# Neighbourhood attention: values and sums of a head pair as column tiles in a bank each, one copy of each at a unit's end

### Which function is being tuned?

```python
s_win = einsum('brqhd,brkwhd->bhrqkw', qg, kb) * scale + bias
s_win = where(col_ok, s_win, NEG_INF)
s_ctx = einsum('brqhd,bchd->bhrqc', qg, kc) * scale
p = softmax(concatenate([s_win, s_ctx], axis=-1), axis=-1)
o = einsum('bhrqk,brkhd->brqhd', p_win, vb) + einsum('bhrqc,bchd->brqhd', p_ctx, vc)
y = concatenate([y_c, y_d], axis=-1) * silu(z)      # y_d is o
```

### What was edited?

The values of the two heads become 64-column operands that go to the two partition halves of bank 4. The 64 columns that hold 2.0 become an operand of their own, and the sums of the two heads go to the two halves of bank 5. A piece has four matmuls instead of two. At a unit's end ScalarE makes one copy of 128 partitions (outputs) and VectorE one (sums); the reciprocal no longer waits for ScalarE, and the wait for ScalarE's copy moves to `finish`.

```diff
--- before.py
+++ after.py
@@ -1490,8 +1490,11 @@
                 q0 = (i0 - 4 * G) * 128
                 last = p == LASTP and c == len(pack) - 1
                 for h in range(2):
-                    m = pe.matmul(bank(4 + h)[:, q0:q0 + ni * 128], VA[:, j, hg, 64 * h:64 * h + 128], PT[n % 3][:, h, o * 128:(o + ni) * 128],
-                                  start=(p == 0), stop=last, skip_group_check=True)
+                    pe.matmul(bank(4)[64 * h:64 * (h + 1), q0:q0 + ni * 128], VA[:, j, hg, 128 * h:128 * h + 64],
+                              PT[n % 3][:, h, o * 128:(o + ni) * 128], start=(p == 0), stop=last, skip_group_check=True)
+                for h in range(2):
+                    m = pe.matmul(bank(5)[64 * h:64 * (h + 1), q0:q0 + ni * 128], VA[:, j, hg, 64:128],
+                                  PT[n % 3][:, h, o * 128:(o + ni) * 128], start=(p == 0), stop=last, skip_group_check=True)
             m.then_inc(np_pe, 1)
 
         for f in range(9):
@@ -1536,8 +1539,7 @@
             act.wait_ge(np_pe, (LASTP + 1) * (u + 1))
             if u > 0:
                 act.wait_ge(no_n, u)
-            act.activation(NO[0:64], bank(4)[0:64], AF.Copy)
-            act.activation(ND[0:64], bank(4)[64:128], AF.Copy).then_inc(no_a, 1)
+            act.activation(NO, bank(4), AF.Copy).then_inc(no_a, 1)
 
         act.preload_act_table_set('exp_and_others')
         bias_exp(0)
@@ -1585,15 +1587,14 @@
             dve.wait_ge(np_pe, (LASTP + 1) * (u + 1))
             if u > 0:
                 dve.wait_ge(no_n, u)
-            dve.tensor_copy(ND[64:128], bank(5)[0:64])
-            dve.tensor_copy(NO[64:128], bank(5)[64:128]).then_inc(no_d, 1)
+            dve.tensor_copy(ND, bank(5)).then_inc(no_d, 1)
             dve.wait_ge(no_d, u + 1)
-            dve.wait_ge(no_a, u + 1)
             dve.reciprocal(ND, ND).then_inc(no_r, 1)
 
         def finish(u):
             hg, G = u // 4, u % 4
             dve.wait_ge(no_r, u + 1)
+            dve.wait_ge(no_a, u + 1)
             dve.wait_ge(nz_d, u + 1)
             dve.tensor_tensor(NSZ[u % 2], NSZ[u % 2], ND, op=ALU.mult).then_inc(no_g, 1)
             dve.wait_ge(no_g, u + 1)
```

### What does the profiler show before the change?

How to read it: one execution, slowest core, us unless ns; L and a number is a source line. 1 busy time by engine, 2 the same in 40 slices (tenths; PEclk the granted TensorE clock), 3 DMA queues, 4 the chain that set the end, 5 groups by cost and what they waited for, 6 DMA issues and landing times.

```text
span 1328.8 us, 18379 instructions; the slowest of 8 cores (1317.7 to 1328.8 us)
## 1 busy us (share of the span) xinstructions
PE 1061.4 (80%) x5972; PEld 402.5 (30%) x5972; DVE 683.0 (51%) x894; ACT 695.8 (52%) x900; POOL 90.7 (7%) x138
## 2 busy tenths in 40 slices
PE   5676686679998988989887865699698888877773
PEld 1232233342222222222333432244243333322321
DVE  0446756552324232231577766352514777676676
ACT  2253543459686867989654542222135676755121
POOL 3101011000000000000011112100100000000001
PEclk9798897889898998999998888699999999887897
DMA  9985244072131154000033334520520303020465
GB/s 173 188 182 96 54 107 64 1 120 52 32 75 43 41 98 110 19 1 1 1 111 95 96 95 114 140 24 0 72 24 1 35 14 57 1 32 1 141 191 190
DMA packets 57289, 96.07 MB, mean 72 GB/s; under 512 B 17383, under 2 KB 37319, under 8 KB 56813
## 3 DMA queue, kind: packets, MB, share of 16 engines
q0 software_dynamic: 36608, 32.18, 17.3%
q1 hardware_dynamic: 20590, 62.72, 15.6%
HBM read 100.53 MB, written 16.81 MB: 88 GB/s over the span
## 4 chain that ended last, share of the span: by engine, by line
PE 45%; DVE 23%; issue 11%; DMA 10%; ACT 8%; POOL 1%; DVEq 1%; ACTq 0%; SPq 0%; POOLq 0%
PE PS L717 7%; PE PS L706 7%; DMA XTB<-x 5%; PE PS L722 4%; PE PS L1463 4%; PE PS L738 3%; PE PS L1493 3%; ACT ARENA L1551 2%; DVE ARENA L772 2%; PE PS L1215 2%; PE PS L1223 2%; PE PS L1442 2%; PE PS L1475 2%; DVE ARENA L1027 2%; PE PS L370 1%
## 5 line engine op out<-in xcount | busy, mean ns | idle before, releaser
L760 ACT ACTIVATE ARENA<-PS 128x1024 bf16<-128x1024 f32 (+1 forms) x296 | 279.5, 1037 | 63.4 <-PE PS L706 61.1
L1551 ACT ACTIVATE ARENA<-PS 128x1024 bf16<-128x1024 f32 (+1 forms) x112 | 108.2, 993 | 72.4 <-PE PS L1475 71.8
L717 PE MATMUL PS<-ARENA 128*64 128x512 bf16 (+1 forms) x592 | 122.9, 412 | 8.6 <-DVE YT L774 8.4
L706 PE MATMUL PS<-ARENA 64*128 64x512 bf16 (+1 forms) x592 | 118.8, 395 | 8.4 <-DVE ARENA L654 7.3
L722 PE MATMUL PS<-ARENA 128*64 128x512 bf16 (+1 forms) x592 | 116.0, 388 | 2.6 <-DVE ARENA L770 2.4
L1463 PE MATMUL PS<-HT,W 128*128 128x512 bf16 (+1 forms) x416 | 100.9, 391 | 0.2 <-ACT ARENA L1528 0.2
L1493 PE MATMUL PS<-ARENA 128*128 128x512 bf16 (+3 forms) x288 | 73.7, 364 | 32.2 <-DVE ARENA L1611 31.3
L770 DVE COPY ARENA<-PS 128x512 f32<-128x512 f32 (+1 forms) x20 | 12.7, 637 | 136.3 <-PE PS L722 136.0
L886 PE MATMUL PS<-ARENA,YT 128*128 128x512 bf16 x288 | 81.9, 449 | 0.0
L1116 PE MATMUL PS<-W,YT 128*128 128x512 bf16 x256 | 62.4, 405 | 21.4 <-DVE ARENA L1138 14.3
L706 PEld LDWEIGHTS PS<-ARENA 64*128 64x128 bf16 x592 | 31.1, 93 | 131.1 <-issue 130.7
(11 more groups left out here) (196 smaller groups left out, 1599.4 us busy)
## 6 DMA issues: line engine op xcount, KB each, us to landing
XTB<-x SPq DMA_DIRECT2D x30, 512.0 KB, 4.6
YT<-w_ada POOLq DMA_DIRECT2D x12, 1024.0 KB, 15.1
xs<-ARENA SPq DMA_DIRECT2D x16, 512.0 KB, 5.3
out<-ARENA SPq DMA_DIRECT2D x16, 512.0 KB, 3.2
XTB<-xs SPq DMA_DIRECT2D x11, 512.0 KB, 5.1
ARENA<-ARENA SPq DMA_DIRECT2D x64, 82.7 KB, 2.1
ARENA<-ARENA SPq DMA_DIRECT2D x64, 65.8 KB, 2.0
W<-w_in POOLq DMA_DIRECT2D x2, 2048.0 KB, 33.6
```

What stands on the lines that cost most here:

```text
L706: m = pe.matmul(PSt[n % 2][:, h * 512:h * 512 + qn], KT[64 * h:64 * (h + 1), kt * 128:(kt + 1) * 128], QT[64 * h:64 * (h + 1), p, q0:q0 + ...
L717: pe.matmul(bank(4 + u % 2)[64 * h:64 * (h + 1), 0:qn], VA0[:, kt, 128 * h:128 * h + 64], PTs[n % 3][:, h, 0:qn], start=first, stop=last)
L760: act.activation(PTs[n % 3][:, :, 0:qn], PSt[n % 2][:, :].rearrange("p (a n) -> p a n", a=2)[:, :, 0:qn], AF.Exp, scale=0.125).then_inc(at ...
L1551: act.activation(PT[n % 3][:, :, 0:used], PSt[n % 2][:, :].rearrange("p (h q) -> p h q", h=2)[:, :, 0:used], AF.Exp).then_inc(ne_a, 1)
```

### What were the times without the change?

| what | us |
|---|---|
| median of 3 runs | 1328.96 (1325.26 to 1363.67) |
| the profiled execution | 1330.39, span 1328.8 (its slowest core) |
| busy: TensorE, ScalarE, VectorE | 1061.4 (80%), 695.8 (52%), 683.0 (51%) |
| value matmuls of the second layer's attention (line 1493) | 73.7 in 288, between 1007.9 and 1228.2 us of the span |
| their idle time ahead, ended by VectorE's line 1611 | 31.3 |
| reciprocals of that attention (line 1592) | 53.6 in 16 |

### What was expected?

No engine was taken as saturated; in second-layer attention TensorE follows VectorE after each of 16 unit ends. 1329 - 18 (earlier reciprocal) + 4 (tile-shape changes) + 1 (small pieces) = 1316 us, range 1304 to 1328 us.

### Faster or slower?

Run time went down by 1.6%.

The changed kernel takes 1304.4 us (median; 1302.21 to 1346.75 in 6 runs), the kernel before 1327.34 us in the same runs. The ratio is 0.9837, 95% interval 0.9812 to 0.9862: 1.6% faster, some 22 us. Medians count every run; ratios leave out runs in a slower state of the chip, such as the one of 1346.75 us. Forecast were 1316 us.

What follows compares the result with a forecast made beforehand.

Steps and rivals of the forecast that it cites:

- The reciprocal starts 1.15 us sooner, 18 us in all: At each of 16 unit ends in second-layer attention: reciprocal 0.7 instead of 1.86 us after the end, saving 18 us.
- Column tiles cost 4 us behind projections and 1 us in small pieces: TensorE's added cost: tile-shape change of 0.1 us behind 43 projections, 4 us; doubled instructions in 128-column pieces, 1 or 2 us.
- the clock stood outside the sum: More gain than the sum was called possible if less waiting lets TensorE hold its clock; no size given.
- 18 - 5 = 13 us: Net forecast gain: 18 us from the earlier reciprocal, less 4 and 1 us for column tiles.
- If pairs did not overlap, 1359 us: Strongest way to end slower: values cost TensorE 0.43 us more in each of 112 steps, 48 us; over 2% slower: 0.04.

### Why the prediction came out as it did

The changed kernel takes 1304.4 us beside 1327.3 before, ratio 0.9837 [0.9812, 0.9862]. Forecast were 1316 us in a range of 1304 to 1328 and, with 0.89, a change of less than 2%. Direction and range hold, the latter barely; the gain is 22 us where 13 were forecast.

**The main cause.** VectorE's chain at a unit's end starts sooner, TensorE idles less for it, and the granted clock hardly falls any more (0.99 over the stage, before 0.91). With the column tiles kept and the old unit's end put back (two copies on each engine, the reciprocal behind both) the kernel took 1326.3 us, ratio 0.9991 [0.9975, 1.0008]: no gain is left. At the same clock the shorter end is worth 12.8 us over 15 units, and the clock that is held another 9.4 us. Both were read by filling TensorE's gaps in either kernel with matmuls whose results nobody reads, which holds the clock at 1.00: the stage (from the first unit's end to the last one's) then takes 195.6 and 182.8 us, without them 206.0 and 183.8.

**"The reciprocal starts 1.15 us sooner, 18 us in all": right in kind, too large.** The 1.86 us from copy to reciprocal were one unit's. The mean of 16 was 1.73, and it is 0.80 now, so 0.94 us. At a held clock the units gained 0.85 us on average: 0.8 to 1.2 us in 13 of 15, but 0.1 and 0.4 us in the two first units of the second and third pair of heads. By the kernel's order of work a projection stands there ahead of the values that wait elsewhere, so TensorE had work meanwhile. A wait has to be counted unit by unit where the units' schedules differ.

**"Column tiles cost 4 us behind projections and 1 us in small pieces": the price of one was right, the sum was not.** Behind a projection the values start 1.82 us after its first matmul instead of 1.74, near the 0.1 us that was priced. But most values behind a projection had been later than 1.74 us anyway: on core 0 of the kernel before 24 of 35 started at 1.82 us or more, about half of these waiting for VectorE or for the copies, and on core 1 of the changed kernel all 32 start at 1.83. With the column tiles alone the stage took 205.2 us, before 206.0; as the reciprocal came 0.13 us sooner there, a cost of up to 2 us could hide in that. That the pairs overlap was read rightly from the first layer's attention: two tiles of 512 columns pass in 0.24 us, one whole matmul in 0.22.

**What failed: the clock stood outside the sum.** It was named as a way to more, at no price. Yet it is 9.4 of the 22 us. In the kernel before the granted clock was 0.91 over the stage and 0.71 in the last four units, which have only one projection each. There TensorE waited twice for 1.8 us, the clock fell to 0.50 (1.2 GHz), and a step behind it lasted 1.51 us instead of 0.86. With TensorE's gaps filled by matmuls whose results nobody reads, the kernel before took 1317.0 us, ratio 0.9913 [0.9876, 0.9950], at a clock of 1.00: its stage 10.4 us shorter by added work alone. The Trainium skill says in "TensorE: Matmul & The Clock Gate", section "What's actually happening", that "the default state is throttled, and activity releases the throttle". This run agrees: added work alone took the clock from 0.91 to 1.00.

**Two errors offset each other, by luck.** 18 - 5 = 13 us were forecast for what measured 12.8 us at a held clock, with both terms too large by about 5 us; what was left to miss, 9 to 10 us, is the clock.

**"If pairs did not overlap, 1359 us"** did not happen, as the pairs do overlap.

### What carries over to other kernels?

Where TensorE waits in every round, look at its granted clock stretch by stretch before pricing a shorter wait. Where the clock falls, add to the wait what the slow steps behind it cost: here 9.4 us beside 12.8 us.

Read such a term from all units, not from one. To learn what the clock alone is worth, fill the gaps with matmuls into a free bank and time that.

Here column tiles that pair up cost TensorE about the same as whole tiles of the same columns (0.56 beside 0.54 us a step), and they can lay results out so that one engine's whole input comes by one copy; the gain here came from that layout.

### What did the runs show of the hardware that was not expected?

The clock answers to small differences in idle time. With the reciprocal 0.24 us sooner (whole tiles, its wait taken away) the stage's mean clock stayed at 0.91; 0.61 us sooner (the changed kernel with the wait put back) it was 0.96, and 0.94 us sooner (the changed kernel) 0.99. The length of one wait alone does not decide: in the kernel before the value matmuls behind a wait of 1.83 us still took 0.59 us, the duration of full clock, and those behind the next one, of 1.80 us, 1.01 us. Nor does the program alone: all cores run the same one, and all lost clock in the first two and the last four of the 15 units, but seven of the eight also in between, and not all in the same unit. In the last units of the changed kernel waits of 1.64 us are still there, at a clock of 0.96 over the stretch:

```profile
1176.44 0.41 PE L1493 MATMUL PS<-ARENA 128*64 128x512 bf16 x2 [0.94 <-DVE ARENA L1612]
...
1179.03 0.41 PE L1493 MATMUL PS<-ARENA 128*64 128x512 bf16 x2 [1.64 <-DVE ARENA L1612]
...
1179.58 0.39 PE L1475 MATMUL PS<-ARENA 64*128 64x256 bf16 x4
```

Here the matmul behind the wait of 1.64 us shows 0.41 us, the duration of full clock. What besides the waits' lengths decides was not tried.
